# Four ring slots of the first expert group freed in pieces, and two w1 tiles of the second group loaded beside the ring

## The chip, the cores and the metric

The kernel runs on one core of a Trainium2 chip. The time is device microseconds of one launch. Before the change the three runs took 1646.7, 1647.17 and 1648.4 us (median 1647.17). One further execution was profiled.

## The reference: what is computed

An encoder trunk of two layers on 256 tokens of width 1024, in float32:

```python
for l in range(DEPTH):                                   # DEPTH = 2
    h = rms_norm(x);  a, b, c = three attention branches of h
    x = x + (sum_i sigmoid(gate_i) * (branch_i @ w_branch[i])) @ w_out[l]
    x = x + cross_attention(rms_norm(x), rms_norm(mem))
    h = rms_norm(x)                                      # top-1 group, top-2 of its 8 experts
    for each expert e that a token chose:                # 32 experts, D_EXPERT = 512
        y_e = (silu(h_e @ w1[l, e]) * (h_e @ w3[l, e])) @ w2[l, e]
    x = x + gated sum of y_e
return rms_norm(x)
```

Each expert has w1 and w3 of 1024 x 512 and w2 of 512 x 1024, that is 2 MB each; the 32 experts of a layer hold 192 MB, and all of it is read in each layer.

## The kernel before

**Staging.** Nearly all weights pass through `ring`, a buffer of `RING` = 12 slots of 1 MB (128 partitions x 2048 floats). Slot use is counted in turns: turn j of a layer uses slot j mod 12. SyncE (queue SP) issues all ring loads in one fixed order; before the load of turn j it waits until the semaphore `slot_free` has reached j + 1, which it has when turn j - 12 has been read. TensorE raises `slot_free` after the last matmul that reads a slot. TensorE waits for the data on `landed[slot]`.

**Turns of a layer.** The list `TURNS` holds 42 loads of the attention part: turns 0 to 37 are w_in, w_uq, w_ukv and w_branch, turns 38 to 41 are the four quarters of w_out, read by `mix_out` (L2094). Then come `EMPTY` turns in which nothing is loaded; they fill the list up so that the expert part begins at a multiple of 12 for its later groups. The last `mix_out` raises `slot_free` by 1 + `EMPTY`. Before the change `EMPTY` is 4, so the list has 46 entries.

**Experts.** The 32 experts are worked in 8 groups (q = 0 to 7) of `QUAD` = 4. A group has 24 tiles of 1 MB: j = 0 to 7 are w1 (two halves of four experts), 8 to 15 are w3, 16 to 23 are w2. For a half of w1 or w3 `experts_round` waits for four tiles, and runs 4 rows r; in each row four matmuls, one for each expert (L1933). After the last row it frees the four slots. The w2 tiles are read at L1998.

**Beside the ring.** Ten tiles of group 0 (`AHEAD`: 8 to 14, 16, 17 and 7) do not use the ring. `load_beside` (L533) puts them into ten places (`extras`) that the attention part no longer needs: k, q, shared, hT, kx_wide, prob, gain and others. The other 14 tiles of group 0 use the ring: 0 to 6, 15 and 18 to 21 first (12 tiles, issued during the out projection and just after it), then 22 and 23 when tiles 0 to 3 have been read. Group 1 follows in the order of its tiles, all through the ring (`quad_turns`, L563).

**Order of the queue.** SP issues, in each layer: the 42 attention loads; 12 ring tiles of group 0; then the ten loads beside the ring, each behind its own wait (two of them earlier); then tiles 22 and 23 of group 0, then group 1, and so on. A wait holds up all that stands behind it.

Of the kernel before, what the change touches and what calls it, by code (L numbers as in the profile page):

```python
# [23 lines left out]
KD = D // P  # L24
# [27 lines left out]
RING = 12  # L52
SLOT = 2048
CAP = 32
QUAD = 4
QUADS = N_EXPERTS // QUAD
# [81 lines left out]
TURNS += [("out", (_half, _kg)) for _half in range(2) for _kg in range(2)]  # L138
EXTRA = 10
AHEAD = [KD + i for i in range(7)] + [2 * KD, 2 * KD + 1, KD - 1]  # L140
EMPTY = -(len(TURNS) - EXTRA) % RING
TURNS += EMPTY * [("empty", 0)]
Q_BASE = len(TURNS) - EXTRA
PER_QUAD = 2 * KD + 2 * (D_EXPERT // P)
PER_LAYER = Q_BASE + QUADS * PER_QUAD
assert PER_QUAD % RING == 0 and Q_BASE % RING == 0

# [44 lines left out]
def bass_hybrid_encoder(nc, x_in, mem_in, pos_in, mix_norm_g, w_in, diff_lambda, diff_subln_g, mla_q_norm_g,  # L192
# [4 lines left out]
    with ctx:  # L197
# [160 lines left out]


        def real_turns(slot, upto):  # L360
            return sum(1 for j in range(upto) if j % RING == slot and
                       (j >= len(TURNS) or TURNS[j][0] != "empty"))

        def wait_turn(eng, l, j):
# [43 lines left out]

        def quad_at(q, j):

            return Q_BASE + j + (sum(a > j for a in AHEAD) if q == 0 else 0)

        def done_at(l, q, j):

# [96 lines left out]
        def _(sp):  # L511
# [16 lines left out]
            def load_beside(l, i):  # L528

                src, at = quad_source(l, 0, AHEAD[i]), 0  # L530
                for part in extras[i]:
                    n = part.shape[1]
                    sp.dma_start(part.rearrange("p (k n) -> p k n", k=1), src[:, :, at:at + n]).then_inc(extra_in[i], 16)  # L533
                    at += n

            for l in range(DEPTH):
# [28 lines left out]
                def last_turns(q):  # L565
# [3 lines left out]
                    for row in range(ROWS_OUT):  # L569
                        cols = slice(row * D, row * D + D)  # L570
                        for i, j in enumerate(js):
                            at = quad_at(q, j)
                            if row == 0:
                                sp.wait_ge(slot_free, l * PER_LAYER + q * PER_QUAD + (at + 1))
                            sp.dma_start(slot_k(at, 1, SLOT)[:, :, cols], quad_source(l, q, j)[:, :, cols])\
                              .then_inc(extra_in[i] if row == 0 else landed[at % RING], 16)

                in_ring = [j for j in range(PER_QUAD) if j not in AHEAD]
                quad_turns(0, in_ring[:RING])
                wait_free(sp, l, T_OUT + 3)  # L580
                load_beside(l, 2)
# [1042 lines left out]
        def _(pe):  # L1624
# [267 lines left out]
                    if c % 4 == 3:  # L1892
                        last.then_inc(S["gathered"], 1)

            def experts_round(S, wait, free, rd, look, extras_in=None, gather_rest=None, at_w3=None, at_look=None, ends=None):
                xts = rd + 1

                def beside_ring(j):
                    return extras_in is not None and j in AHEAD

                def weights(j):

                    if beside_ring(j):
                        i = AHEAD.index(j)
                        pe.wait_ge(extra_in[i], extras_in * 32 + 16 if i < 2 else (extras_in * 16 + 16) * len(extras[i]))
                        return lambda c: beside(i, c)
                    wait(j)
                    w = slot_flat(quad_at(0, j) if extras_in is not None else j)
# [6 lines left out]
                for m in range(2):  # L1915
                    if m == 1 and at_w3 is not None:
                        at_w3()
                    for part in range(2):
                        if part == 1 and m == 0:
                            if gather_rest is not None:  # L1920
                                gather_rest()
                            pe.wait_ge(S["xt_dve"], xts)
                        ws, in_ring = [], 0
                        for e in range(QUAD):
                            j = m * KD + part * QUAD + e
                            ws.append(weights(j))
# [101 lines left out]
            for l in range(DEPTH):  # L2028
# [154 lines left out]
                for q in range(QUADS):  # L2183
# [24 lines left out]
                        gather(S, l * QUADS + CHECK + 1)  # L2208

                    def wait_main(j):  # L2210
                        at = quad_at(q, j)
                        s = at % RING
                        pe.wait_ge(landed[s], l * (16 * real_turns(s, PER_LAYER)) + q * (16 * PER_QUAD // RING)
                                   + 16 * real_turns(s, at + 1))
                    experts_round(S, wait_main, slot_free, l * QUADS + q, looks_ahead(q),
                                  extras_in=l if q == 0 else None,
                                  gather_rest=(lambda: gather(S, l * QUADS + 1, (1,))) if q == 0 else None,
                                  at_w3=(lambda: mem_turn_copied(l + 1)) if q == MEM_TURN and l < DEPTH - 1 else None,
                                  at_look=(lambda: pe.wait_ge(kx_copied, l + 2)) if q == MEM_KEYS and l < DEPTH - 1
# [28 lines left out]
```

## Time and profile before

| | us |
|---|---|
| median of three runs | 1647.17 |
| the profiled execution | 1647.28 |
| its span (first to last instruction) | 1645.5 |
| PE busy in the span | 1344.3 |
| DMA queue of SP, share of 16 engines' span | 77.0% |
| 8 KB-row loads `ring<-in_w_dram`, median from issue to landing (360 of them) | 19.0 |

The page cuts the span into 40 slices of 41.1 us. The experts of layer 0 are slices 9 to 19, those of layer 1 slices 29 to 39. In such a slice a 9 in the row DMA says that the 16 DMA engines were busy for 90% of it or more; the row GB/s says what they moved. "Granted clock" (PEclk) is TensorE's clock, in tenths of full speed.

### The profile page before, as it was taken

Reading aid. Unit: us, or ns where it says so; the run is one execution under the profiler, and the core shown is the slowest. Engines: PE = TensorE matmul, PEld = TensorE weight load, DVE = VectorE, ACT = ScalarE, POOL = GpSimd, SP = SyncE. Lnnn points to the kernel's source line nnn. Section 1 sums busy time; section 2 is a strip of 40 time slices with the busy share of each in tenths; the row PEclk is TensorE's granted clock in tenths of the full one; section 3 lists DMA queues with packets and bytes.
Section 4 is the critical chain, followed back from the end, with each engine's and each line's share of the span. In section 5 each row is a group of like instructions: output and inputs, shape, how many; then the busy total and the mean of one; then the engine's idle time right before and its main releaser. Section 6 shows DMA issues by size and latency. Waiting matters only on the chain.

```text
span 1645.5 us, 18201 instructions
## 1 busy us (share of the span) xinstructions
PE 1344.3 (82%) x7594; PEld 796.7 (48%) x7594; DVE 509.2 (31%) x1007; ACT 242.0 (15%) x587; POOL 33.5 (2%) x46
## 2 busy tenths in 40 slices
PE   8999999999666666677699999999996675667566
PEld 7886688855122122233268857886642121322212
DVE  4235464434211212221112462643531211211121
ACT  2214410032010000000021244000410000000002
POOL 2000000001000000000000000000100000000000
PEclk9999999999888788788899999999998788887877
DMA  9933246259999999999996323533899999999996
GB/s 293 328 121 116 77 131 218 103 212 386 412 421 421 421 420 422 421 420 421 420 344 206 117 88 94 188 144 107 327 372 422 422 420 422 420 421 421 421 422 283
DMA packets 141606, 503.87 MB, mean 306 GB/s; under 512 B 9168, under 2 KB 82960, under 8 KB 93392
## 3 DMA queue, kind: packets, MB, share of 16 engines
q1 hardware_dynamic: 137920, 494.41, 77.0%
q0 software_dynamic: 1712, 4.04, 0.9%
q10 hardware_dynamic: 1888, 4.19, 0.7%
q8 instruction: 64, 1.05, 0.3%
q14 instruction: 22, 0.18, 0.0%
HBM read 501.56 MB, written 1.05 MB: 305 GB/s over the span
## 4 chain that ended last, share of the span: by engine, by line
PE 54%; DMA 39%; SPq 2%; DVE 2%; issue 1%; ACT 1%; DVEq 0%; ACTq 0%
DMA ring<-in_w_dram 38%; PE banks L1671 24%; PE banks L1933 7%; PE banks L1998 5%; PE banks L1677 4%; PE banks L2094 3%; SPq L563 2%; PE banks L1835 1%; PE banks L1845 1%; DMA k<-in_w_xkv_dram 1%; PE banks L1866 1%; PE banks L1887 1%; PE banks L2129 1%; PE banks L2080 1%; PE banks L1729 1%
## 5 line engine op out<-in xcount | busy, mean ns | idle before, releaser
L1933 PE MATMUL banks<-ring,v 128*32 128x512 f32 x1920 | 300.0, 767 | 177.2 <-DMA ring<-in_w_dram 169.8
L1671 PE MATMUL banks<-hT,ring 128*128 128x256 f32 x1440 | 317.6, 380 | 0.9 <-ACT kx_wide L822 0.5
L1671 PEld LDWEIGHTS banks<-hT,ring 128*128 128x128 f32 x1440 | 271.9, 190 | 43.3 <-issue 5.3
L1933 PEld LDWEIGHTS banks<-ring,v 128*32 128x32 f32 x1920 | 80.8, 136 | 382.5 <-issue 380.0
L1998 PE MATMUL banks<-ring,probT 128*32 128x512 f32 x960 | 143.5, 721 | 82.4 <-DMA ring<-in_w_dram 75.5
L1998 PEld LDWEIGHTS banks<-ring,probT 128*32 128x32 f32 x960 | 37.7, 130 | 171.8 <-issue 162.0
L1348 DVE COPY q<-banks 128x512 f32<-128x512 f32 x16 | 11.1, 692 | 239.0 <-PE banks L1998 208.6
L1887 PE MATMUL banks<-v,h 128*128 128x128 f32 x512 | 67.2, 293 | 12.2 <-issue 11.9
L1887 PEld LDWEIGHTS banks<-v,h 128*128 128x128 f32 x512 | 63.8, 206 | 26.9 <-issue 26.9
L1344 DVE TENSOR_TENSOR q<-banks,q 128x512 f32<-128x512 f32 x16 | 11.1, 692 | 211.5 <-PE banks L1933 211.5
L1677 PE MATMUL banks<-ring,hT 128*128 128x256 f32 x256 | 57.2, 381 | 0.0
L1337 DVE TENSOR_SCALAR q<-q 128x512 f32<-128x512 f32 x16 | 6.8, 427 | 161.9 <-ACT q L834 161.9
L1671 PE MATMUL banks<-h,ring 128*128 128x256 f32 x256 | 56.6, 379 | 0.0
L2094 PE MATMUL banks<-ring,q 128*128 128x512 f32 x128 | 56.3, 592 | 0.0
L1963 PE MATMUL banks<-q,v 128*128 128x512 f32 x112 | 55.1, 615 | 0.2
L1442 DVE RECIPROCAL prob<-prob 128x512 f32<-128x512 f32 x16 | 53.6, 3353 | 0.6
L1339 DVE RECIPROCAL q<-q 128x512 f32<-128x512 f32 x16 | 53.6, 3353 | 0.6
L1677 PEld LDWEIGHTS banks<-ring,hT 128*128 128x128 f32 x256 | 48.1, 190 | 8.3 <-issue 1.3
L1671 PEld LDWEIGHTS banks<-h,ring 128*128 128x128 f32 x256 | 48.6, 190 | 6.6
L1353 DVE TENSOR_TENSOR x<-x,banks 128x512 f32<-128x512 f32 x64 | 44.0, 687 | 17.2 <-PE banks L1963 15.4
L834 ACT ACTIVATE q<-banks 128x512 f32<-128x512 f32 x16 | 9.6, 597 | 257.7 <-PE banks L1933 257.7
L829 ACT ACTIVATE v<-banks 128x512 f32<-128x512 f32 x14 | 8.4, 597 | 257.4 <-PE banks L1887 257.4
(318 smaller groups left out, 1288.9 us busy)
## 6 DMA issues: line engine op xcount, KB each, us to landing
ring<-in_w_dram SPq DMA_DIRECT2D x360, 1024.0 KB, 19.0
ring<-in_w_in_dram SPq DMA_DIRECT2D x52, 1024.0 KB, 10.2
ring<-in_w_branch_dram SPq DMA_DIRECT2D x8, 1024.0 KB, 5.1
ring<-in_w_out_dram SPq DMA_DIRECT2D x8, 1024.0 KB, 5.9
ring<-in_w_branch_dram SPq DMA_DIRECT2D x8, 512.0 KB, 3.5
k<-in_w_dram SPq DMA_DIRECT2D x4, 1024.0 KB, 8.6
shared<-in_w_dram SPq DMA_DIRECT2D x4, 1024.0 KB, 11.9
ring<-in_w_dram SPq DMA_DIRECT2D x8, 512.0 KB, 20.2
```

Source lines behind the costliest of these rows:

```text
L563: sp.dma_start(slot_k(at, 1, SLOT), quad_source(l, q, j)).then_inc(landed[at % RING], 16)
L1339: nc.vector.reciprocal(act_e, act_e).then_inc(S["silu_step"], 1)
L1353: nc.vector.tensor_tensor(xs, xs, bank[END_BANKS[c] if last else (5, 2)[c % 2]][:, :], ALU.add).then_inc(S["added"], 1)
L1442: nc.vector.reciprocal(e, e).then_inc(gate_step, 1)
L1671: last = nc.tensor.matmul(dst, w[:, k, cols], src[:, k, :], start=k == 0, stop=k == kn - 1)
L1677: last = nc.tensor.matmul(dst, src[:, k, t * P:(t + 1) * P], w[:, k], start=k == 0, stop=k == kn - 1)
L1729: last = nc.tensor.matmul(b[64 * odd:64 * odd + 64, j * SEQ:(j + 1) * SEQ], w[:, k, 2 * j + odd, 0:C_NOPE], cT[:, k, :], start=k == 0, sto ...
L1887: last = nc.tensor.matmul(b[:, c % 4 * P:(c % 4 + 1) * P], h_rows[:, t, c // ROWS_IN, c % ROWS_IN, :], sel[:, t, :], start=t == 0, stop=t ...
L1933: last = nc.tensor.matmul(bank[2 + m][e * CAP:(e + 1) * CAP, :], xt[:, k, e * CAP:(e + 1) * CAP], ws[e](r), start=k == 0, stop=k == KD - 1)
L1963: nc.tensor.matmul(bank[(5, 2)[t]][:, :], selwT[:, t * P:(t + 1) * P], yexp[:, half * 512:half * 512 + 512], start=True, stop=True)\
L1998: last = nc.tensor.matmul(bank[6 + half][e * CAP:(e + 1) * CAP, :], hiddenT[:, k, e * CAP:(e + 1) * CAP], ws[e](2 * r + half), start=k == ...
L2094: last = nc.tensor.matmul(bank[SUM_BANKS[o]][:, :], q0[:, 4 * kg + k, t * P:(t + 1) * P], w[:, k, :], start=kg == 0 and k == 0, stop=kg == ...
```

## The change

Three things are changed together.

1. `AGAIN`: tiles 6 and 7 of group 1 (w1) are loaded beside the ring too, into places 4 and 5 (`AGAIN_AT`: a part of shared, and hT), once all w3 tiles of group 0 have been read. The group then has 22 ring tiles. So that the later groups stay aligned, `EMPTY` becomes 6 and the list `TURNS` has 48 entries; the ring tiles of group 0 begin at turn 48 and no longer at 46.
2. The slots of tiles 0 to 3 of group 0 are freed in steps: TensorE raises `slot_free` by 1 after row 0, by 1 after row 1 and by 2 after the last row.
3. The four tiles that go into these slots (22 and 23 of group 0, 0 and 1 of group 1) are loaded in three pieces each (`cut_turns`): columns 0 to 511 after the first step, 512 to 1023 after the second, 1024 to 2047 after the third. That is 12 loads in place of 4; rows of the pieces are 2 KB and 4 KB long, those of a whole tile 8 KB.

```diff
 AHEAD = [KD + i for i in range(7)] + [2 * KD, 2 * KD + 1, KD - 1]
-EMPTY = -(len(TURNS) - EXTRA) % RING
+AGAIN, AGAIN_AT = [KD - 2, KD - 1], [4, 5]
+EMPTY = -(len(TURNS) - EXTRA - len(AGAIN)) % RING
 TURNS += EMPTY * [("empty", 0)]
-Q_BASE = len(TURNS) - EXTRA
+Q_BASE = len(TURNS) - EXTRA - len(AGAIN)
+CUT = len(TURNS) + RING
+CUT_COLS = ((0, 512, 1), (512, 1024, 2), (1024, 2048, QUAD))
...
         def quad_at(q, j):
-            return Q_BASE + j + (sum(a > j for a in AHEAD) if q == 0 else 0)
+            return Q_BASE + j + {0: sum(a > j for a in AHEAD) + len(AGAIN), 1: sum(a > j for a in AGAIN)}.get(q, 0)
...
+                def cut_turns(tiles):
+                    for lo, hi, freed in CUT_COLS:
+                        for i, (q, j) in enumerate(tiles):
+                            sp.wait_ge(slot_free, l * PER_LAYER + CUT + freed)
+                            sp.dma_start(ring[:, (CUT + i) % RING:(CUT + i) % RING + 1, lo:hi],
+                                         quad_source(l, q, j)[:, :, lo:hi]).then_inc(landed[(CUT + i) % RING], 16)
...
-                quad_turns(0, in_ring[RING:])
-                for q in range(1, QUADS):
+                cut_turns([(0, j) for j in late] + [(1, j) for j in range(QUAD - len(late))])
+                quad_turns(1, range(QUAD - len(late), AGAIN[0]))
+                sp.wait_ge(slot_free, done_at(l, 0, 2 * KD - 1))
+                for i, j in zip(AGAIN_AT, AGAIN):
+                    load_beside(l, i, 1, j)
+                quad_turns(1, range(AGAIN[-1] + 1, PER_QUAD))
+                for q in range(2, QUADS):
...
                                 last = nc.tensor.matmul(bank[2 + m][e * CAP:(e + 1) * CAP, :], xt[:, k, e * CAP:(e + 1) * CAP],
                                                         ws[e](r), start=k == 0, stop=k == KD - 1)
+                            if extras_in is not None and j == QUAD - 1 and r < 2:
+                                last.then_inc(free, 1)
+                                in_ring -= 1
                         if in_ring:
                             last.then_inc(free, in_ring)
```

The rest of the diff counts the semaphores anew for this (`real_turns`, `wait_main`, `weights`).

The first place is SP after the loads beside the ring. Of before, with the kernel's names for the tensors (in_w1_dram and so on) and the semaphore that each waits for:

```order
L533 DMA hT<-in_w3_dram 128x2048 [waits logits_made]
L533 DMA kx_wide<-in_w3_dram 128x2048 [waits chosen_made]
L563 DMA ring<-in_w2_dram 128x2048 [waits slot_free] x2
L563 DMA ring<-in_w1_dram 128x2048 [waits slot_free] x8
L563 DMA ring<-in_w3_dram 128x2048 [waits slot_free] x8
```

And of the change, at the same place:

```order
L536 DMA hT<-in_w3_dram 128x2048 [waits logits_made]
L536 DMA kx_wide<-in_w3_dram 128x2048 [waits chosen_made]
L586 DMA ring<-in_w2_dram 128x512 [waits slot_free] x2
L586 DMA ring<-in_w1_dram 128x512 [waits slot_free] x2
L586 DMA ring<-in_w2_dram 128x512 [waits slot_free] x2
L586 DMA ring<-in_w1_dram 128x512 [waits slot_free] x2
L586 DMA ring<-in_w2_dram 128x1024 [waits slot_free] x2
L586 DMA ring<-in_w1_dram 128x1024 [waits slot_free] x2
L566 DMA ring<-in_w1_dram 128x2048 [waits slot_free] x4
L536 DMA shared<-in_w1_dram 128x2048 [waits slot_free]
L536 DMA hT<-in_w1_dram 128x2048
L566 DMA ring<-in_w3_dram 128x2048 [waits slot_free] x8
```

Four whole loads became 12 pieces, and two w1 tiles go to shared and hT in place of the ring.

The second place is TensorE at the first half of w1 and of its second half in group 0; `landed` and its number name the ring slot. Of before:

```order
L1933 MATMUL banks<-ring,v 32x512 [waits landed11,landed0,landed10,landed1,main_added,first_xt]
L1933 MATMUL banks<-ring,v 32x512 x7
L1933 MATMUL banks<-ring,v 32x512 [waits main_xt_act]
L1933 MATMUL banks<-ring,v 32x512 x7
L1887 MATMUL banks<-v,h 128x128 [waits main_sel_made]
L1887 MATMUL banks<-v,h 128x128 x7
L1933 MATMUL banks<-ring,v 32x512 [waits landed4,landed3,extra9_in,landed2,main_xt_dve]
```

And of the change:

```order
L1955 MATMUL banks<-ring,v 32x512 [waits landed1,landed2,landed0,landed3,main_added,first_xt]
L1955 MATMUL banks<-ring,v 32x512 x7
L1955 MATMUL banks<-ring,v 32x512 [waits main_xt_act]
L1955 MATMUL banks<-ring,v 32x512 x7
L1887 MATMUL banks<-v,h 128x128 [waits main_sel_made]
L1887 MATMUL banks<-v,h 128x128 x7
L1955 MATMUL banks<-ring,v 32x512 [waits landed6,landed5,extra9_in,landed4,main_xt_dve]
```

TensorE's own order is the same; tiles 0 to 3 now lie in slots 0 to 3 and no longer in 10, 11, 0 and 1, and all ring tiles of group 0 moved on by two turns.

## Rows read from the trace of the kernel before

**Rows 1.** The page, 40 slices: granted clock, DMA share in tenths, GB/s.

```profile
PEclk9999999999888788788899999999998788887877
DMA  9933246259999999999996323533899999999996
GB/s 293 328 121 116 77 131 218 103 212 386 412 421 421 421 420 422 421 420 421 420 344 206 117 88 94 188 144 107 327 372 422 422 420 422 420 421 421 421 422 283
```

**Rows 2.** The page, the chain that ended last, by engine and by line.

```profile
PE 54%; DMA 39%; SPq 2%; DVE 2%; issue 1%; ACT 1%; DVEq 0%; ACTq 0%
DMA ring<-in_w_dram 38%; PE banks L1671 24%; PE banks L1933 7%; PE banks L1998 5%; PE banks L1677 4%; PE banks L2094 3%; SPq L563 2%; PE banks L1835 1%; PE banks L1845 1%; DMA k<-in_w_xkv_dram 1%; PE banks L1866 1%; PE banks L1887 1%; PE banks L2129 1%; PE banks L2080 1%; PE banks L1729 1%
```

**Rows 3.** The chain in order of time: start us, us, what.

```profile
418.02 20.03 DMA ring<-in_w_dram
...
1228.85 12.45 DMA ring<-in_w_dram
...
1610.80 21.00 DMA ring<-in_w_dram
```

**Rows 4.** Layer 0 by windows: stretch, busy us of each engine, PEclk, DMA share, GB/s.

```profile
340.00:355.00 15.00, 15.00 (x69) 8.84 (x68) 6.12 (x25) 4.67 (x16) 0.00 (x0) 1.00 0.58 211
358.00:389.00 31.00, 28.36 (x186) 19.01 (x188) 19.16 (x93) 15.27 (x45) 5.12 (x4) 1.00 1.02 416
389.00:390.00 1.00, 1.00 (x12) 0.26 (x8) 0.00 (x0) 0.00 (x0) 0.00 (x0) 1.00 0.86 360
390.00:391.00 1.00, 1.00 (x12) 0.13 (x4) 0.00 (x0) 0.00 (x0) 0.00 (x0) 1.00 0.16 66
391.00:392.00 1.00, 1.00 (x12) 0.93 (x9) 0.00 (x0) 0.00 (x0) 0.00 (x0) 1.00 0.00 0
392.00:394.00 2.00, 1.22 (x15) 1.03 (x17) 0.84 (x2) 0.00 (x0) 0.00 (x0) 1.00 0.95 266
430.00:820.00 390.00, 258.69 (x1622) 101.73 (x1618) 73.29 (x110) 22.24 (x42) 0.00 (x0) 0.82 1.01 421
```

**Rows 5.** Layer 1 by windows.

```profile
1169.00:1200.00 31.00, 28.50 (x186) 19.01 (x189) 19.03 (x93) 15.16 (x45) 5.14 (x4) 1.00 1.02 418
1200.00:1204.00 4.00, 3.88 (x36) 2.25 (x28) 0.09 (x1) 0.00 (x0) 0.00 (x0) 1.00 0.50 143
1204.00:1223.00 19.00, 17.65 (x162) 8.24 (x166) 7.55 (x9) 2.18 (x4) 0.00 (x0) 1.00 1.01 423
1223.00:1226.00 3.00, 3.00 (x36) 0.90 (x32) 0.00 (x0) 0.26 (x1) 0.56 (x1) 1.00 0.40 117
1240.00:1620.00 380.00, 246.97 (x1496) 89.17 (x1496) 67.12 (x81) 16.64 (x30) 0.00 (x0) 0.81 1.01 421
```

**Rows 6.** SP's issues in order of time: start us, us, line, what, count.

```profile
350.48 0.33 SPq L563 DMA_DIRECT2D ring<-in_w_dram  x1
355.56 2.45 SPq L563 DMA_DIRECT2D ring<-in_w_dram  x5
383.84 0.33 SPq L533 DMA_DIRECT2D kx_wide<-in_w_dram  x1
391.21 7.21 SPq L563 DMA_DIRECT2D ring<-in_w_dram  x6
1224.02 0.82 SPq L563 DMA_DIRECT2D ring<-in_w_dram  x2
```

**Rows 7.** TensorE in layer 0, w1 and w3 of group 0: start us, us, line, what.

```profile
387.50 3.64 PE L1933 MATMUL banks<-ring,v 128*32 128x512 f32 x32
400.81 0.59 PE L1933 MATMUL banks<-hT,v 128*32 128x512 f32 x1
```

**Rows 8.** The load of kx_wide in layer 0: KB, us to landing.

```profile
kx_wide<-in_w_dram SPq DMA_DIRECT2D x1, 1024.0 KB, 7.9
```

**Rows 9.** Loads with 2 KB rows (w_out), then with 4 KB rows, by windows.

```profile
1072.00:1076.00 4.00, 4.00 (x20) 3.51 (x20) 0.21 (x1) 0.00 (x0) 0.00 (x0) 1.00 1.05 386
1625.00:1627.00 2.00, 2.00 (x22) 0.47 (x16) 0.00 (x0) 0.00 (x0) 0.00 (x0) 1.00 1.02 410
```

More of the change, by code:

```diff
@@ L360, in real_turns @@
         def real_turns(slot, upto):
-            return sum(1 for j in range(upto) if j % RING == slot and
+            return sum(len(CUT_COLS) if CUT <= j < CUT + QUAD else 1 for j in range(upto) if j % RING == slot and
                        (j >= len(TURNS) or TURNS[j][0] != "empty"))
@@ L526, in load_tables, with load_beside @@
                              .broadcast_to([P, DEPTH * 4 * A_DH])).then_inc(con_in, 16)
-            def load_beside(l, i):
-                src, at = quad_source(l, 0, AHEAD[i]), 0
+            def load_beside(l, i, q=0, j=None):
+                src, at = quad_source(l, q, AHEAD[i] if j is None else j), 0
                 for part in extras[i]:
@@ L576, in last_turns @@
                               .then_inc(extra_in[i] if row == 0 else landed[at % RING], 16)
+                def cut_turns(tiles):
[4 more added lines that the diff above has]
+                                         quad_source(l, q, j)[:, :, lo:hi]).then_inc(landed[(CUT + i) % RING], 16)
                 in_ring = [j for j in range(PER_QUAD) if j not in AHEAD]
+                late = in_ring[RING:]
                 quad_turns(0, in_ring[:RING])
@@ L1893, in gather, with experts_round @@
                         last.then_inc(S["gathered"], 1)
-            def experts_round(S, wait, free, rd, look, extras_in=None, gather_rest=None, at_w3=None, at_look=None, ends=None):
+            def experts_round(S, wait, free, rd, look, extras_in=None, again_in=None, gather_rest=None, at_w3=None, at_look=None, ends=None):
                 xts = rd + 1
                 def beside_ring(j):
-                    return extras_in is not None and j in AHEAD
+                    return extras_in is not None and j in AHEAD or again_in is not None and j in AGAIN
                 def weights(j):
                     if beside_ring(j):
-                        i = AHEAD.index(j)
-                        pe.wait_ge(extra_in[i], extras_in * 32 + 16 if i < 2 else (extras_in * 16 + 16) * len(extras[i]))
+                        if again_in is not None:
+                            i = AGAIN_AT[AGAIN.index(j)]
+                            pe.wait_ge(extra_in[i], again_in * 32 + 32)
+                        else:
+                            i = AHEAD.index(j)
+                            pe.wait_ge(extra_in[i], extras_in * 32 + 16 if i < 2 or i in AGAIN_AT
+                                       else (extras_in * 16 + 16) * len(extras[i]))
                         return lambda c: beside(i, c)
                     wait(j)
-                    w = slot_flat(quad_at(0, j) if extras_in is not None else j)
+                    w = slot_flat(quad_at(0 if extras_in is not None else 1 if again_in is not None else 2, j))
                     return lambda c: w[:, c * 512:(c + 1) * 512]
@@ L2210, in wait_main @@
                     def wait_main(j):
-                        at = quad_at(q, j)
+                        at = q * PER_QUAD + quad_at(q, j)
                         s = at % RING
-                        pe.wait_ge(landed[s], l * (16 * real_turns(s, PER_LAYER)) + q * (16 * PER_QUAD // RING)
-                                   + 16 * real_turns(s, at + 1))
+                        pe.wait_ge(landed[s], l * (16 * real_turns(s, PER_LAYER)) + 16 * real_turns(s, at + 1))
                     experts_round(S, wait_main, slot_free, l * QUADS + q, looks_ahead(q),
                                   extras_in=l if q == 0 else None,
+                                  again_in=l if q == 1 else None,
                                   gather_rest=(lambda: gather(S, l * QUADS + 1, (1,))) if q == 0 else None,
```

## The prediction, made before the result was known

> **What bounds the kernel now.** I read four views, from the whole to the place of the change. The page's 40 slices come first [rows 1]: in the expert stretches (slices 9 to 19 and 29 to 39) the DMA row stands at 9 and moves about 421 GB/s, while between them, in the attention parts, it drops to 2 to 6 tenths. TensorE's granted clock is lower in the expert slices, but it does not set the time there: the chain [rows 2] gives 38% of the span to the landing of `ring<-in_w_dram`, and in order of time [rows 3] it is a run of such landings from 418 us in layer 0, and from 1228.85 to the end of layer 1. So the experts of a layer end when the last megabyte has landed, and that is: the time at which the DMA engines begin to work without a pause, plus the bytes still to move at 421 GB/s (430 to 820 us and 1240 to 1620 us, share 1.01 [rows 4, 5]), plus the pauses in between. One tile of 1 MB, 1.0486 million bytes, costs 1.0486 / 0.421 = 2.49 us.
>
> Next come the windows around the start of the experts. In layer 0 the engines are full from 358 to 389 us (416 GB/s), at 360 in the next microsecond, then nearly idle until SP's next loads, issued at 391.21, arrive [rows 4, 6]. In layer 1 there are two such pauses: 1200 to 1204 at 143 GB/s, and 1223 to 1226 at 117 GB/s [rows 5]. The first is the wait for tiles 0 to 3 to be read, the second the wait for the first half of w2: SP's next issue is at 1224.02 [rows 6]. In layer 0 that second pause is missing, since by the code GpSimd and ScalarE load the memory's weights and tokens for layer 1 there.
>
> Last, the stretch before the experts, where the loads of group 0 start. From 340 to 355 us the DMA share is only 0.58 [rows 4]; SP issues one tile at a time, each when one part of the out projection has been read (350.48), and at 355.56 the last part frees five slots and five loads go out in 2.45 us [rows 6]. From then on the DMA has a backlog: the five tiles, then the loads beside the ring. This is the first place that the change touches.
>
> **Part 1: two more empty turns.** A ring tile of group 0 needs the slot of 12 turns before. It moves from turn 46 + i to 48 + i, so it waits for turn 36 + i in place of 34 + i: each of the first tiles goes out two steps later, and the last step, at 355.56, frees seven slots and not five. The issue instants themselves don't move, for they are TensorE's. Two megabytes that so far went into the idle share before 355 us now stand in the backlog behind it: 2 x 2.49 = 4.98 us more of full DMA, in each layer. The bounds of this term are 0 (if the stretch from 358 to 389 had room for them) and 5.0. At 416 GB/s and a share of 1.02 [rows 4], and 418 and 1.02 in layer 1 [rows 5], it has none, and I take +5.0.
>
> Is anyone late by it? kx_wide, the last load before the experts, is issued at 383.84 and takes 7.9 us [rows 6, 8], so it lands at 391.7, and with the shift at 396.7. TensorE reads it with hT at 400.81 [rows 7], 4.1 us later. The others are issued earlier and stand ahead of it. So nothing waits on TensorE, and the shift costs only DMA time.
>
> **Part 2: the two tiles beside the ring.** These are the same bytes at another place of the order. They are released by the last read of w3, and so give the DMA 2 x 2.49 us of work before the w2 slots come free. Without them 8 tiles can be issued between the first pause and 1224.02 (four in the slots of the first half of w1, three in those of the second, one in that of w3 tile 15). With them 10 can, and in layer 1 the stream then reaches from about 1201 + 5 (the backlog) to 1206 + 10 x 2.49 = 1231, past 1224.02. The second pause of layer 1 goes: (423 - 117) / 423 x 3 = 2.2 us. In layer 0 there is nothing to win.
>
> **Part 3: freeing and loading in pieces.** The 32 records of the first half take 3.64 us from 387.50 [rows 7], 0.91 us for a row, so the steps come at 388.4, 389.3 and 391.2, where SP issued at 391.21 before. The first pause is closed: in layer 0 (360 in one microsecond, 66, 0, and 266 for two, against 421) it is 0.15 + 0.84 + 1.0 + 0.74 = 2.7 us; in layer 1 (423 - 143) / 423 x 4 = 2.65 us. But part 1 alone closes it too. With the backlog longer by 5.0 us the DMA is busy until about 390 + 5 = 395, and whole tiles issued at 391.21 would be in time, for their first bytes move within the next one to two microseconds (266 GB/s in 392 to 394). The pieces are then without work of their own, and only their price stays.
>
> That price: loads with 2 KB rows at full share move 386 GB/s, those with 4 KB rows 410 [rows 9], whole tiles 421. A megabyte costs 2.72, 2.56 and 2.49 us. Two megabytes of each kind a layer: 2 x 0.23 + 2 x 0.07 = 0.6 us. Bounds: 0, if the w_out rows are slow for their source and not their length; 1.2, twice that, if eight loads of 256 KB also leave small holes. I take 0.6. The eight more issues take SP about 0.5 us each (five in 2.45 us), 4 us beside a backlog of 5, with no TensorE wait behind them. The rise of the semaphore after rows 0 and 1 rides on a matmul and costs nothing.
>
> The Trainium skill, in DMA: Bandwidth & Descriptors, Bandwidth, has the rule to batch loads to 1 MiB or more, and its fit gives each load 2.0 us and its bytes at 436 GB/s; if 12 pieces were paid one after the other this would come to some 24 us a layer more than their bytes. The trace does not bear that out: 512 KB loads in a row move 410 GB/s [rows 9], so the fixed part lies beside other loads. The table at the head of the same page sets line rate from 512 B; by it the pieces are free and the sum is 1.2 us smaller. The 386 against 421 speaks against that as well.
>
> **The sum.** Layer 0: 5.0 + 0.6 - 2.7 = +2.9 us. Layer 1: 5.0 + 0.6 - 2.65 - 2.2 = +0.75, call it 0.8. Both go to the end, since each layer's experts are bound by the DMA to their last tile and what follows waits for it. Together +3.7 us on the profiled execution of 1647.28 us (span 1645.5 and 1.8 around it), that is 1651.0; the median of the runs is 0.1 lower, so 1650.9. A difference under 0.2% (3.3 us) can't be told from none in this kernel, so the forecast lies just past that edge on the slow side.
>
> **The rivals.**
>
> *The pauses go and the backlog costs nothing* (faster). If the DMA engines took in the two late megabytes before 390 us, what is left are the pauses: -2.7 - 2.65 - 2.2 + 1.2 = -6.4 us, 1640.9. For it speaks the share of 0.58 before 355 us, which shows room nearby. Against it: that room is ahead of the release, and behind it the rate is already 416. It is also the case if I have miscounted the turns and the empty ones don't hold slots back.
>
> *The engines' lag is no longer made good* (slower by more). The page gives one share for 16 engines. In 389 to 391 us it falls from 0.86 to 0.16 and not at once [rows 4]: some engines finish about 1 us after the rest. A pause lets the slow ones catch up; a stream without one carries their lag on to the last tile, which is complete only when its slowest engine is. Price: up to 1 us for each layer, +5.7 in all, 1653.0. It decides if the same engine is behind at the start and at the end; if it is another, it costs nothing.
>
> *The pieces are cheap* (no change to be told). With row length free, or with a small part of the delayed loads absorbed, the sum is +2.5: 1649.8. For it: the w_out rows come from a matrix of another shape.
>
> *A load comes too late for TensorE.* kx_wide has 4.1 us to spare. If it were that late, TensorE would wait, but the DMA has a lead over it again by then, and the end would not move. This rival has no price of its own, and I give it nothing.
>
> *The change doesn't do what it says.* The pieces could all be issued together at 391. Then it goes as in part 3 without them; the time is the forecast's.
>
> **How the numbers follow.** The forecast with its own range of 1649.0 to 1652.5: 0.60. The lag carried on: 0.15. Cheap pieces: 0.17. The pauses alone, faster: 0.08. Slower by over 0.2% (above 1650.5) takes 0.36 of the forecast's 0.60 and all of the lag, 0.51. Within 0.2% takes the other 0.24 and the cheap pieces, 0.41. Faster is 0.08. The range that should hold 8 in 10 is 1647.8 to 1653.5: it leaves out the faster case and the far ends of the others.
>
> **What would show it.** In the profile after, SP's issue at 355.6 should be seven loads and no longer five; the share should stay near 1.0 from 358 us through 394 and on to 430, with no window under 0.9; in layer 1 the same from 1169 to 1240. The window in which the pieces move (about 395 to 400 in layer 0) should show some 390 GB/s. Tiles that follow the pieces should land about 2.9 us later in layer 0 than before, and the first attention matmuls of layer 1 start as much later. I am wrong if a pause remains while the time grows, if the windows before 355 us move as much as before, or if the last tile of layer 0 lands earlier.

## The result and the profile after

The changed kernel took 1653.12 us, the median of eight runs (1651.45 to 1653.91); the kernel before, run beside it, 1648.34 (1646.7 to 1649.81). The ratio is 1.0031, with a 95% interval of 1.0022 to 1.004: 3.6 to 6.6 us slower, middle 4.8 us. The forecast was a loss of 3.7 us and a time of 1650.9, in a range of 1647.8 to 1653.5.

The page of the changed kernel, the row of the DMA share and that of the GB/s in 40 slices:

```profile
DMA  9933246159999999999996323531899999999996
GB/s 293 328 119 116 77 132 217 51 225 408 412 421 422 421 419 422 421 421 421 420 345 204 117 88 94 191 141 60 328 413 421 421 421 421 420 421 421 421 421 270
```

Against [rows 1] the eighth slice (about 288 to 329 us) moved 51 GB/s in place of 103, which is two tiles less, and the tenth (about 370 to 411 us) 408 in place of 386, and in layer 1 the 28th and the 30th changed in the same way (60 for 107, 413 for 372): bytes went from before the last step of the out projection to behind it. The full slices, at 419 to 422, are the same.

SP's issues (start us, us, line, what, count), the places of [rows 6]:

```profile
355.64 3.45 SPq L566 DMA_DIRECT2D ring<-in_w_dram  x7
...
383.93 0.33 SPq L536 DMA_DIRECT2D kx_wide<-in_w_dram  x1
388.73 8.02 SPq L586 DMA_DIRECT2D ring<-in_w_dram  x12
```

The last step of the out projection now frees seven slots (355.64) and not five. The 12 pieces follow the load of kx_wide from 388.73 on, 2.5 us before the four whole tiles went out.

The windows of both layers, as in [rows 4, 5]; the last three columns are granted clock, DMA share and GB/s:

```profile
340.00:355.00 15.00, 15.00 (x68) 8.86 (x68) 6.20 (x26) 4.73 (x17) 0.00 (x0) 1.00 0.59 210
358.00:389.00 31.00, 28.35 (x187) 19.00 (x189) 19.25 (x93) 15.34 (x45) 5.12 (x4) 1.00 1.02 416
389.00:390.00 1.00, 1.00 (x16) 0.30 (x12) 0.00 (x0) 0.00 (x0) 0.00 (x0) 1.00 1.09 442
390.00:391.00 1.00, 1.00 (x12) 0.13 (x4) 0.00 (x0) 0.00 (x0) 0.00 (x0) 1.00 1.00 418
391.00:392.00 1.00, 1.00 (x11) 0.83 (x8) 0.00 (x0) 0.00 (x0) 0.00 (x0) 1.00 1.05 438
392.00:394.00 2.00, 1.22 (x11) 1.03 (x10) 0.74 (x2) 0.00 (x0) 0.00 (x0) 1.00 1.00 418
394.00:400.00 6.00, 6.00 (x56) 1.85 (x60) 2.67 (x5) 0.60 (x1) 0.00 (x0) 1.00 1.03 389
400.00:430.00 30.00, 23.56 (x186) 9.95 (x178) 8.77 (x12) 2.17 (x4) 1.85 (x2) 0.96 1.02 404
...
1200.00:1204.00 4.00, 4.00 (x40) 2.38 (x43) 1.49 (x10) 0.77 (x2) 0.00 (x0) 1.00 1.01 411
1223.00:1226.00 3.00, 2.31 (x26) 0.69 (x27) 0.15 (x1) 0.66 (x2) 0.00 (x0) 1.00 1.03 429
1240.00:1620.00 380.00, 239.18 (x1504) 86.74 (x1499) 66.59 (x80) 17.23 (x31) 0.00 (x0) 0.82 1.01 421
```

Both pauses are gone: from 358 to 430 us no window is under a share of 1.0, where it was 0.16 and 0.00 in 390 to 392 [rows 4]; in layer 1, 1200 to 1204 moved 411 GB/s and not 143, and 1223 to 1226 429 and not 117 [rows 5]. Layer 1 runs 3.5 us later there, but the pauses haven't only moved: from 1198 to 1232 no window of 2 us is under a share of 0.96. The pieces, in 394 to 400, moved 389 GB/s. So every pause that the change aims at was closed, and the kernel is slower.

To see what a layer wins or loses in bytes, a fixed window is a good start: 60 us from the issue of kx_wide, which TensorE's work places (in run 3 alone it is late for another reason). Of before, layer 0 and layer 1:

```profile
383.84:443.84 60.00, 47.96 (x372) 20.28 (x376) 19.04 (x34) 5.18 (x14) 1.84 (x2) 0.91 0.98 395
1194.58:1254.58 60.00, 50.66 (x392) 21.34 (x396) 19.03 (x34) 5.18 (x14) 0.56 (x1) 0.93 0.95 389
```

Of the changed kernel:

```profile
383.93:443.93 60.00, 46.86 (x360) 19.92 (x364) 19.05 (x34) 5.17 (x14) 1.85 (x2) 0.92 1.02 409
1198.06:1258.06 60.00, 48.34 (x384) 20.61 (x388) 19.05 (x34) 5.17 (x14) 0.56 (x1) 0.96 1.02 416
```

In layer 0 it moved 14 GB/s more for 60 us, which is 14 x 60 / 421 = 2.0 us of loads ahead; but it had two tiles more to move, 4.98 us. It is 3.0 us behind. In layer 1 it is (416 - 389) x 60 / 421 = 3.85 ahead, less 4.98: 1.1 behind. Together 4.1 us. This sum (GB/s against before, times 60 / 421, less 4.98 where two tiles were moved back) serves for all runs below. Its rounding is about 0.1 us a layer. It sees these 60 us alone; how the rest of the way to the last tile went is in the table of runs 7 and 8.

### The profile page after: what moved, and what is told of

Its sections match the earlier page's. It is cut to its first block, busy times and chain, and to the rows that moved or that the text cites. A ratio compares the mean times of both kernels' runs of the same rounds, so it can differ in the third digit from the quotient of the medians.

```text
span 1651.3 us, 18217 instructions
## 1 busy us (share of the span) xinstructions
PE 1339.0 (81%) x7594; PEld 796.2 (48%) x7594; DVE 509.2 (31%) x1007; ACT 241.8 (15%) x587; POOL 33.4 (2%) x46
## 4 chain that ended last, share of the span: by engine, by line
PE 54%; DMA 40%; SPq 2%; DVE 2%; issue 1%; ACT 1%; DVEq 0%; ACTq 0%
DMA ring<-in_w_dram 38%; PE banks L1688 24%; PE banks L1955 6%; PE banks L2023 5%; PE banks L1694 4%; PE banks L2119 3%; SPq L566 2%; PE banks L1852 1%; PE banks L1862 1%; DMA k<-in_w_xkv_dram 1%; PE banks L1883 1%; PE banks L1904 1%; PE banks L2154 1%; PE banks L2105 1%; PE banks L1746 1%
## 5 line engine op out<-in xcount | busy, mean ns | idle before, releaser
L1955 PE MATMUL banks<-ring,v 128*32 128x512 f32 x1888 | 295.4, 757 | 185.7 <-DMA ring<-in_w_dram 173.2
```

## The experiments

The changed kernel stands at 1.0031 throughout. "Against before" is the ratio of the runs times 1648 us.

**1. Whole tiles, with the six empty turns.**

```diff
-                cut_turns([(0, j) for j in late] + [(1, j) for j in range(QUAD - len(late))])
-                quad_turns(1, range(QUAD - len(late), AGAIN[0]))
+                quad_turns(0, late)
+                quad_turns(1, range(AGAIN[0]))
...
-                            if extras_in is not None and j == QUAD - 1 and r < 2:
-                                last.then_inc(free, 1)
-                                in_ring -= 1
```

> The change without its pieces: six empty turns and the two tiles beside the ring stay, the four tiles are freed and loaded whole. Theory (the two more empty turns move two loads of each layer behind the last step of the out projection, 5.0 us of backlog a layer, and this backlog alone closes the first pause; the pieces only cost 0.6 us a layer): no pause between 358 and 430 us, and 1.2 us less than the changed kernel, that is +3.6 us on the kernel before (ratio 1.0022). Rival A (the loss is the price of the pieces): the loss goes with them, ratio 1.0000 or under. Rival B (the pieces are what closes the first pause): it opens again in both layers, 2.7 us each, about +9 us (ratio 1.0055).

Measured: 1.0023 (1.0014 to 1.0032), +3.8 us. The windows 392 to 394 and 394 to 400 of this run:

```profile
392.00:394.00 2.00, 1.79 (x20) 0.60 (x24) 1.24 (x4) 0.00 (x0) 0.00 (x0) 1.00 0.99 406
394.00:400.00 6.00, 6.00 (x64) 1.81 (x60) 3.42 (x2) 0.60 (x1) 0.00 (x0) 1.00 1.02 425
```

And its 60 us from the issue of kx_wide, layer 0 and layer 1:

```profile
382.13:442.13 60.00, 47.81 (x368) 20.29 (x372) 19.05 (x34) 5.17 (x14) 1.84 (x2) 0.92 1.02 413
1196.06:1256.06 60.00, 49.59 (x388) 21.12 (x392) 19.05 (x34) 5.17 (x14) 0.56 (x1) 0.94 1.02 420
```

There is no pause without the pieces either: the backlog of the two empty turns closes it alone. Rival B falls, and so does rival A, since the loss stays. By the sum the run is 2.4 us behind in layer 0 and 0.6 in layer 1, 3.0 in all; the changed kernel is 4.1 behind. The pieces therefore cost 1.1 us, where 1.2 had been said; the ratios say 1.3, though their intervals overlap.

**2. The pieces alone, with four empty turns.**

```diff
-AGAIN, AGAIN_AT = [KD - 2, KD - 1], [4, 5]
+AGAIN, AGAIN_AT = [], []
...
-                quad_turns(1, range(QUAD - len(late), AGAIN[0]))
...
-                quad_turns(1, range(AGAIN[-1] + 1, PER_QUAD))
+                quad_turns(1, range(QUAD - len(late), PER_QUAD))
```

> The kernel before with the freeing and loading in pieces alone: four empty turns, no tile of group 1 beside the ring. Theory: the first pause closes in both layers (-2.7 and -2.65 us), the pieces cost 0.6 us each; in layer 1 the eight tiles then run out 2 us earlier while the w2 slots come free at the same time, so the second pause grows from 2.2 to 4.2 us. Layer 0 -2.1, layer 1 0.0, sum -2.1 us (ratio 0.9987). Rival A (pieces are what costs in the change): slower than before, +1 to +5 us. Rival C (the second pause does not grow): -4.1 us (0.9975).

Measured: 0.9996 (0.9987 to 1.0005), -0.7 us. The same 60 us:

```profile
382.06:442.06 60.00, 49.28 (x372) 20.48 (x376) 19.05 (x34) 5.18 (x14) 1.84 (x2) 0.92 1.01 400
1194.24:1254.24 60.00, 49.93 (x388) 21.13 (x392) 19.05 (x34) 5.17 (x14) 0.56 (x1) 0.95 0.97 389
```

Layer 0 is 0.7 us ahead and not 2.1; where the other 1.4 us went, run 4 shows. Layer 1 stands still as forecast, but not for the reason given. The stretches of its first and of its second pause, before:

```profile
1198.00:1214.00 16.00, 15.22 (x139) 5.82 (x142) 6.72 (x10) 0.98 (x2) 0.00 (x0) 1.00 0.88 353
1219.00:1229.00 10.00, 9.31 (x74) 3.08 (x72) 1.87 (x3) 1.58 (x3) 0.56 (x1) 1.00 0.83 330
```

And in this run:

```profile
1198.00:1214.00 16.00, 15.22 (x140) 5.73 (x144) 6.54 (x9) 0.98 (x2) 0.00 (x0) 1.00 0.97 354
1219.00:1229.00 10.00, 9.30 (x72) 2.79 (x70) 1.71 (x3) 1.43 (x3) 0.56 (x1) 1.00 0.81 325
```

The engines are busy in the first pause (0.97 for 0.88) and move no more bytes (354 for 353). So nothing was won there, and the second pause, (421 - 325) x 10 / 421 = 2.3 us after 2.2, had nothing to take up. The theory's 4.2 us for it was wrong, and the 0.0 for the layer came out by luck. Rival A (slower by 1 to 5 us) is refuted again; rival C has the second pause right and the gain wrong.

**3. Sixteen empty turns in the kernel before: a dose of the backlog.**

```diff
-EMPTY = -(len(TURNS) - EXTRA) % RING
+EMPTY = -(len(TURNS) - EXTRA) % RING + RING
```

> The kernel before with twelve more empty turns (16): all twelve ring tiles of group 0 wait for the last step of the out projection, so that seven more tiles than before go out behind it; nothing else changes. Theory: 7 x 2.49 = 17.4 us of backlog a layer, less the pauses that it closes (2.7 in layer 0, 2.65 and 2.2 in layer 1): +14.7 and +12.6, sum +27.3 us (ratio 1.0166); SP issues twelve loads in a row at about 355 us. Rival D (a backlog ahead of the experts costs nothing, as long as TensorE has its tiles in time): within 2 us of before; TensorE would wait some 8 us for kx_wide in the last quarter of w3, and the DMA would not notice.

Measured: 1.0171 (1.0157 to 1.0184), +28.2 us; the profiled span is 27.2 us longer than that of before. SP's issues in the profile:

```profile
353.49 8.31 SPq L563 DMA_DIRECT2D ring<-in_w_dram  x12
...
359.70 2.10 SPq L563 DMA_DIRECT2D ring<-in_w_dram  x1
361.85 2.10 SPq L533 DMA_DIRECT2D q<-in_w_dram  x1
```

The issue at 359.70 is the last of the twelve. kx_wide, which TensorE wants for the last quarter of w3, went out at

```profile
390.80 0.43 SPq L533 DMA_DIRECT2D kx_wide<-in_w_dram  x1
```

Seven more tiles in each layer behind the last step cost what was said. With the pauses of before added again (7.55 us), 27.2 + 7.55 over 14 tiles is 2.48 us for each, one tile at 421 GB/s. TensorE's longest waits for loads at the start of the experts of layer 0 in this run (who, for whom: us, times, longest):

```profile
PE banks L1933 <- DMA v<-in_w_dram: 6.2, 1, 6.2
PE banks L1933 <- DMA kx_wide<-in_w_dram: 1.3, 1, 1.3
```

TensorE lost 7.5 us on loads that came late, and the kernel none of it beyond the bytes: rival D had the sum of the waits right (8 us, though it put them all on kx_wide) and the result wrong.

**4. The two new empty turns moved to the end of group 1.**

```diff
-EMPTY = -(len(TURNS) - EXTRA - len(AGAIN)) % RING
+EMPTY = -(len(TURNS) - EXTRA) % RING
...
-            return Q_BASE + j + {0: sum(a > j for a in AHEAD) + len(AGAIN), 1: sum(a > j for a in AGAIN)}.get(q, 0)
+            return Q_BASE + j + {0: sum(a > j for a in AHEAD), 1: -sum(a < j for a in AGAIN)}.get(q, 0)
...
+                                      + (len(AGAIN) if again_in is not None and part == 1 else 0))
```

> The change with its two more empty turns moved: four stay ahead of group 0 as before, two stand at the end of group 1, where the DMA has several tiles in hand; pieces and the two tiles beside the ring stay. Theory: nothing of the out projection moves (SP issues five tiles at 355.6), both pauses go, pieces cost 0.6 a layer: -2.1 in layer 0, -4.25 in layer 1, sum -6.4 us on the kernel before (ratio 0.9961), 11 us under the changed kernel. Rival A (pieces are the cost): no better than the changed kernel, 1.002 to 1.003. Rival E (a stream without pauses keeps the lag of its slowest DMA engine): 1 to 2.4 us of it lost again, about -4 to -5 us (0.9970 to 0.9976).

Measured: 0.9993 (0.9984 to 1.0002), -1.2 us. The loss of the change is gone (1.0002 is below 1.0022), so it came from the place of the two empty turns. The gain did not come: the theory's 0.9961 is outside the interval, and so is rival E's 0.9970 to 0.9976. The windows in which the pieces of layer 0 move, and the 60 us of both layers:

```profile
388.00:390.00 2.00, 2.00 (x19) 1.01 (x12) 0.00 (x0) 0.00 (x0) 0.00 (x0) 1.00 0.92 326
390.00:394.00 4.00, 3.22 (x31) 1.66 (x33) 1.78 (x4) 0.00 (x0) 0.00 (x0) 1.00 0.91 272
394.00:396.00 2.00, 2.00 (x24) 0.65 (x20) 0.00 (x0) 0.34 (x1) 0.00 (x0) 1.00 1.00 377
```

```profile
381.88:441.88 60.00, 50.33 (x372) 20.82 (x376) 14.56 (x31) 4.58 (x13) 1.85 (x2) 0.89 1.01 399
1195.30:1255.30 60.00, 49.63 (x400) 21.15 (x404) 19.04 (x34) 5.18 (x14) 0.56 (x1) 0.94 1.01 406
```

In 388 to 394 us the share is 0.92 and 0.91, and the rate 326 and 272 GB/s. The pieces, issued from 386.68 on, meet DMA engines with little or nothing queued. In the changed kernel the same loads stood behind 5 us of backlog and moved 389. The pause of 2.7 us was filled with slow loads: layer 0 is 0.6 us ahead and not 2.1, layer 1 2.4 and not 4.25. Of these 3.0 us the runs show 1.2; the lag of this run, in the table below, is among the largest.

**5. The same with two halves of 4 KB rows.**

```diff
-CUT_COLS = ((0, 512, 1), (512, 1024, 2), (1024, 2048, QUAD))
+CUT_COLS = ((0, 1024, 1), (1024, 2048, QUAD))
```

> As the run with the empty turns at the end of group 1, but the four tiles are loaded in two halves with 4 KB rows (columns 0 to 1023 after row 1, the rest after row 3), 8 loads in place of 12. The run before it gained 1.2 us and not 6.4; in its profile the 2 KB pieces, which there have no backlog ahead of them, moved only 234 to 340 GB/s for 7 us. Theory F (small pieces that meet an empty queue are slow: gaps between them and packets of twice to ten times the usual length): 4 KB rows halve that; pause of 0.8 us left in each layer, 0.3 us for the rows, -1.5 in layer 0, -3.5 in layer 1, -5 us without lag, -2.5 us (ratio 0.9985) with the lag of the slowest engine as it was in that run. Rival G (the size does not matter, the loss is all lag of the slowest engine): the same as that run, 0.9993, and mean landings as far ahead of before as there.

Measured: 0.9992 (0.9983 to 1.0001), -1.3 us.

```profile
381.61:441.61 60.00, 46.90 (x368) 20.06 (x372) 14.57 (x31) 4.58 (x13) 1.85 (x2) 0.94 0.99 396
1195.07:1255.07 60.00, 48.87 (x392) 20.90 (x396) 19.05 (x34) 5.18 (x14) 0.56 (x1) 0.96 0.99 402
```

0.1 us ahead in layer 0, 1.8 in layer 1: longer rows did not help, against what theory F said of them (-5 us, or -2.5 with lag). Rival G has the ratio, 0.9992 for 0.9993, but it wanted the loads as far ahead as in run 4, and they are 0.5 us less ahead in each layer. The windows count bytes and not the lag of one engine, so the loss is not all lag.

**6. The same with whole tiles: the two tiles beside the ring alone.** The edit is that of run 1 on top of that of run 4.

> As the run with the empty turns at the end of group 1, but the four tiles are freed and loaded whole; only the two tiles beside the ring are left of the change. Theory F: the first pause is there again (2.7 us in layer 0, 2.65 in layer 1), the second is gone but for what is left between the tenth tile and 1224 us: 10 tiles reach 1228, so none: layer 0 0.0, layer 1 -2.2, sum -2.2 us (ratio 0.9987), all loads at 421 GB/s. Rival G (lag): 0 to 1 us gained, since a stream without the second pause carries more lag; the landings averaged over the 16 engines would still be 2.2 us ahead in layer 1.

Measured: 0.9994 (0.9985 to 1.0003), -1.0 us.

```profile
382.88:442.88 60.00, 49.34 (x376) 20.66 (x376) 14.56 (x31) 4.71 (x14) 1.85 (x2) 0.94 0.98 395
1193.69:1253.69 60.00, 49.75 (x400) 21.21 (x404) 19.05 (x34) 5.18 (x14) 0.56 (x1) 0.94 0.98 402
```

Nothing in layer 0, 1.8 us ahead in layer 1 against 2.2 forecast. By the windows the tiles beside the ring are what is worth something in the change, and it is the second pause of layer 1, as theory F said; the runs can't tell it from none.

**7 and 8. Both kernels profiled again**, without an edit.

> The kernel before, profiled once more, for how far the slowest DMA engine is behind the mean of 16 at the last expert tile of a layer when nothing is changed (1.7 us in both layers in the first profile; 2.2 and 2.9 us in the changed kernel, 3.3 and 1.7, and 4.6 and 3.4 us in two runs of the experiments). If the pauses are what keeps it small, it is again 1.5 to 2.0 us; if it is chance, it lies anywhere from 1.5 to 4.

> The changed kernel, profiled once more, for the same: if the missing pauses make the lag, 2 to 3 us again in both layers; if it is chance, anywhere from 1.5 to 4. Mean landing of the last expert tile of layer 0, counted from the issue of kx_wide, 445.1 us again (442.2 in the kernel before).

Single times: 1647.91 us for before and 1653.0 for the changed kernel. The second profile of before moved 395 and 390 GB/s in the two windows of 60 us, the second of the changed kernel 409 and 416: the bytes repeat to 1 GB/s.

A load completes in 16 steps, one for each engine. The expectations count by these steps: "landing" is the time from the issue of kx_wide to the mean of the 16 steps of the layer's last expert tile, "lag" how far the slowest step is behind that mean. In us, with the issue of kx_wide in layer 0 (run 3, where that issue was late, is left out):

| | issue | landing, layer 0 | lag | landing, layer 1 | lag |
|---|---|---|---|---|---|
| before | 383.8 | 442.2 | 1.7 | 435.6 | 1.7 |
| before, again | 381.8 | 442.4 | 4.1 | 435.5 | 1.7 |
| changed | 383.9 | 445.1 | 2.2 | 436.7 | 2.9 |
| changed, again | 382.6 | 445.7 | 3.4 | 436.5 | 2.4 |
| run 1 | 382.1 | 444.7 | 2.4 | 436.3 | 2.4 |
| run 2 | 382.1 | 442.0 | 3.3 | 435.7 | 1.7 |
| run 4 | 381.9 | 442.0 | 4.6 | 433.3 | 3.4 |
| run 5 | 381.6 | 443.8 | 2.8 | 433.8 | 2.0 |
| run 6 | 382.9 | 442.2 | 1.7 | 433.7 | 2.9 |
| run 9 | 383.0 | 445.1 | 1.9 | 435.9 | 2.4 |
| run 10 | 382.5 | 445.2 | 2.9 | 435.8 | 1.7 |

In all of these it is 366.8 us from the slowest step of layer 0 to the issue of kx_wide in layer 1, and 13.7 us from the slowest step of layer 1 to the end of the span. So a row, with 366.8 and 13.7, adds up to its span (before: 1645.5), and each microsecond of start, landing or lag is one of the kernel's time. The start varies by 2.3 us and the lag in layer 0 by 2.9, whatever the kernel. Single runs of one kernel spread over 3 us or more, and this is enough to make them.

Where does the lag come from? In layer 0 the two kernels overlap, and before reaches 4.1 us with its pauses. In layer 1 they don't: 1.7 twice against 2.9 and 2.4. But it was not carried on from a pause that is missing. Behind the second pause before is better (tiles that land 35 to 45 us behind the issue of kx_wide: 0.3 us in both profiles, against 1.4 and 1.0), and at 175 to 205 us nothing is left of that (1.2 and 1.2 against 1.2 and 1.0). The lag then grows in jumps: in layer 1 of before at 1438 and, in the second profile, 1439 us; in the changed kernel at 1400 and 1567, and again at 1401 and 1568. Just before each of the four later jumps, at 1437.1, 1437.5, 1566.3 and 1566.1, the trace has a packet of 16 KB of another queue (q8, kind `instruction` on the page) that took 1.03 to 1.1 us. In the expert stretches of the twelve traces (400 to 826 and 1230 to 1634 us), 40 of the 42 places where the lag grew by more than 0.9 us from one tile to the next have such a packet in the 6 us before; of all tiles 27% have one. How large the lag is at the last tile thus goes with when the last such jump came. Why it comes where it does is open.

**9. Pieces again, but all issued after the last row**, with four empty turns and nothing of group 1 beside the ring: they come when the four whole tiles did.

```diff
-CUT_COLS = ((0, 512, 1), (512, 1024, 2), (1024, 2048, QUAD))
+CUT_COLS = ((0, 512, QUAD), (512, 1024, QUAD), (1024, 2048, QUAD))
...
-                            if extras_in is not None and j == QUAD - 1 and r < 2:
-                                last.then_inc(free, 1)
-                                in_ring -= 1
```

> The run with the pieces alone, but the four slots are freed together after the last row, so that all 12 pieces go out after it, as the four whole tiles did before. It tells apart why pieces moved at 230 to 340 GB/s in the run with the pieces alone, where the DMA engines had nothing queued ahead of them. Counted from the issue of kx_wide to the mean landing of the last expert tile of layer 0 (442.3 us in the kernel before, 442.0 with the pieces alone). Theory F (small loads on an empty queue are slow in themselves): 1.5 to 2 us more than before, 443.8 to 444.3, and the first 7 us of the pieces again at about 300 GB/s. Rival H (they are slow because they are written into slots that TensorE still reads): the pieces cost only their row length, 0.6 us, 442.9, at 386 GB/s and more.

Measured: 1.0011 (1.0001 to 1.0021), +1.8 us. The windows from SP's first piece on, and the 60 us:

```profile
390.00:392.00 2.00, 2.00 (x20) 1.79 (x16) 0.00 (x0) 0.00 (x0) 0.00 (x0) 1.00 0.34 91
392.00:396.00 4.00, 3.22 (x31) 1.01 (x33) 1.79 (x4) 0.00 (x0) 0.00 (x0) 1.00 0.89 261
396.00:398.00 2.00, 2.00 (x24) 0.65 (x20) 0.58 (x2) 0.60 (x1) 0.00 (x0) 1.00 1.02 347
```

```profile
382.97:442.97 60.00, 48.24 (x364) 20.22 (x368) 19.05 (x34) 5.18 (x14) 1.85 (x2) 0.90 0.97 383
1196.75:1256.75 60.00, 48.00 (x388) 20.67 (x392) 19.05 (x34) 5.18 (x14) 0.56 (x1) 0.97 0.97 387
```

TensorE no longer reads the slots, and the pieces still move 261 GB/s for four microseconds: rival H falls. In the first 60 us, 12 GB/s under before is 1.7 us lost in layer 0. By the landing that theory F had been stated for, it is 445.1 us, 2.8 over before, where the theory had 1.5 to 2. The other 1.2 us were lost far behind the pieces, in a dip from 615 to 619 us (299 GB/s, where before moved 424 in 612 to 616). Runs 5 and 10 have the same dip (248 GB/s in 612 to 616, 295 in 614 to 618), which is why run 5, too, lands 1.5 us late in layer 0 with its window 0.1 ahead. Whether these edits make the dip or chance does is not shown. In layer 1 only 0.3 is lost, because the second pause there takes it up: at 372 GB/s in 1225 to 1231 us it is 0.7 us in place of 2.2.

**10. Two halves, all after the last row.** The edit is that of run 9 with `((0, 1024, QUAD), (1024, 2048, QUAD))`.

> The same with two halves of 4 KB rows in place of three pieces, 8 loads, all after the last row. Theory F: slow too, 1 to 1.5 us more than before, 443.3 to 443.8. Rival H: only the row length, 0.3 us, 442.6.

One run, 1650.34 us, 1.6 over the median of before beside it (1648.71).

```profile
382.47:442.47 60.00, 46.99 (x360) 19.96 (x364) 19.03 (x34) 5.17 (x14) 1.85 (x2) 0.92 0.96 381
1197.36:1257.36 60.00, 48.93 (x384) 20.68 (x388) 19.04 (x34) 5.17 (x14) 0.56 (x1) 0.96 0.96 388
```

2.0 us lost in layer 0, over the 1 to 1.5 of theory F, and by the landing, with the dip, 2.9. So 8 loads of 512 KB are no better than 12 of 256 and 512 KB. Small loads on an empty queue are slow, but not in proportion to their number or their rows. SP is not the limit: its 12 issues of run 9 took 6.39 us (from 390.34 on), 0.53 us each in the mean, which is 490 GB/s even for loads of 256 KB, and with twice the bytes for an issue run 10 is no faster. Single packets show a little more. In 392 to 396 us of run 9 half of the 502 packets of 2 KB took 84 ns, as behind a backlog, but the mean is 111 ns and the longest 1134; in 395 to 399 us of the changed kernel, 721 packets, the mean is 87 and the longest 228. A part of the packets is long where the queue is short; why is open.

## Why the prediction was right

**The time and the range.** 1653.12 us lies in the range that should hold 8 in 10 (1647.8 to 1653.5), by 0.4 us. It is outside the 1649.0 to 1652.5 that the forecast gave as its own, and at the value of the rival with the lag (1653.0). The parts below are right; the sum of the time is short by 1.2 us for the level of the runs, which was higher than in the three shown before (1648.34 for 1647.17), and by 1.0 us for the lag in layer 1, which the sum leaves out and a rival has. That the time is still inside the range owes something to luck; the loss itself, 4.8 us (3.6 to 6.6) for 3.7, does not.

**Two more empty turns, +5.0 us a layer: right.** The steps of SP's issues came as described (seven at 355.64), and the dose of run 3 gave 2.48 us a tile where the sum had 2.49. The lower bound, that the stretch from 358 us had room, is excluded: it moved 416 GB/s before and after. Run 4, which takes nothing but this away, is free of the loss.

**TensorE is not late: right.** The load of kx_wide in layer 0 of the changed kernel (KB, us to landing), and TensorE at the first rows of w1 and of the second half of w3:

```profile
kx_wide<-in_w_dram SPq DMA_DIRECT2D x1, 1024.0 KB, 13.1
```

```profile
387.60 3.64 PE L1955 MATMUL banks<-ring,v 128*32 128x512 f32 x32
...
400.90 0.59 PE L1955 MATMUL banks<-hT,v 128*32 128x512 f32 x1
```

It landed at 383.93 + 13.1 = 397.0, forecast 396.7, and was read with hT at 400.90. Run 3 shows that TensorE could even have waited.

**The pieces, 0.6 us a layer and no work of their own: right.** 1.1 us between run 1 and the changed kernel by the windows of 60 us (0.8 and 1.2 by the landings of its two profiles), and 389 GB/s in the window of the pieces, where run 1 moved 425. The lower bound, that the w_out rows were slow for their source, is excluded with it: the pieces come from w1 and w2 and are as slow. But the price holds only behind a backlog. The forecast took it from rows of a saturated stretch [rows 9], which was right for this kernel, and the same price then failed in the expectations of runs 2 and 4.

**The pauses, 2.7, 2.65 and 2.2 us: right in place, the last a little large.** The second pause of layer 1 gave 1.8 us in run 6.

**The sum.** Layer 0 was 2.9 and came out at 3.0; layer 1 was 0.8 and came out at 1.1; 3.7 against 4.1 by the windows. The landings of both profiles of each kernel say 3.1 and 1.0, which is 4.1 again. To this comes the lag: the same in layer 0 (2.8 for 2.9 in the mean of two), 1.0 us more in layer 1 (2.65 for 1.7). That makes 5.1 for the 4.8 (3.6 to 6.6) of the runs. Two profiles of each kernel are few for the last term.

**The rivals.** The one in which the backlog costs nothing is refuted by run 3 and the window of 358 to 389 us. The one with the lag has its size half right (1.0 us and not 2.0) and its mechanism wrong: the lag that before loses in its pause is back 140 us later, and what differs at the end are later jumps. The one with the cheap pieces (1649.8) is refuted: they cost 1.1 us.

What the change bought is 7.5 us less of pauses, and what it paid is 10 us of backlog and 1.1 us of small loads. It closed the first pause twice over, with the backlog and with the pieces, and one closing would have done. No version tried beats the kernel before clearly; the best by its windows is run 4 (3.0 us ahead), whose runs give 0.9984 to 1.0002.

## What to carry to other kernels

When loads are the bound, count the bytes that are still to be moved from the first moment without a pause; a buffer slot that is held empty for alignment ahead of that moment costs a full tile of time, and one held empty in the middle of the saturated stretch nothing that showed here. A pause is worth closing only if what fills it moves at the full rate, so look at GB/s and not at the busy share: in run 4 the share was 0.91 and the rate two thirds. A fixed window from an event that the change does not move (here 60 us from one issue) repeated to 0.15 us in two profiles of each kernel, where 11 runs of a kernel left an interval of 1.5 us to each side. But it sees only its own stretch: follow the stream to its last tile as well, for in layer 0 a dip 230 us further on took another 1.2 to 1.7 us in three runs.

## What the runs showed of the hardware

**Small loads need work ahead of them.** 256 KB loads with 2 KB rows moved 389 GB/s behind a backlog (changed kernel, 394 to 400 us) and 261 to 272 GB/s for four microseconds without one (runs 9 and 4); whole tiles after a pause are back at full rate after one window of 1 us. In the second profile of before:

```profile
390.00:391.00 1.00, 1.00 (x10) 0.89 (x8) 0.00 (x0) 0.00 (x0) 0.00 (x0) 1.00 0.99 139
391.00:397.00 6.00, 5.22 (x49) 1.59 (x52) 2.55 (x6) 0.60 (x1) 0.00 (x0) 1.00 1.00 419
```

The Trainium skill, in DMA: Bandwidth & Descriptors, Bandwidth, gives the rule to batch loads to 1 MiB or more. The traces agree where the queue is empty; behind a backlog the loss was only 8%, 389 against 421.

**A row costs 9 ns and its bytes.** A packet here is one row of one load. The quickest tenth and often half of them take 84 ns for 2 KB, 159 for 4 KB and 309 for 8 KB (before, run 3, run 9 and the changed kernel): 75 ns for each 2 KB, and 9 ns on top. With 16 engines this is an estimate of 390, 412 and 424 GB/s; the windows moved 386 to 389, 410 and 421. The pieces have two packets more for each row of 8 KB, 1024 a layer, and 1024 x 9 ns / 16 = 0.58 us, the 0.6 of the forecast.

**One packet of another queue sets the slowest engine back by 1 to 1.5 us.** These are the jumps of the lag under runs 7 and 8: 16 KB, q8, 0.95 to 1.11 us each in the four profiles of the two kernels, 18 in the experts of layer 1. Not each of them makes a jump.

**SP's issue can slow when ten loads are under way.** In run 3, with ten loads issued and not yet landed, an issue took 2.10 us (359.70 and after) in place of 0.3 to 0.5, near the 2.49 us in which a tile lands. That is how a backlog reaches the queue's other loads: kx_wide went out at 390.80 in run 3 and not at 383.84 as before. Two of the 12 pieces of the changed kernel, behind ten and eleven loads, took 1.72 and 1.54 us. But hT at 379.67 in the changed kernel went out behind ten loads in 0.33 us, so the number alone does not decide it.
